# A Fourier transform along the tokens, split into even and odd tokens

**Profile.** How to read it: one execution, slowest core, us unless ns; L and a number is a source line. 1 busy time by engine, 2 the same in 40 slices (tenths; PEclk the granted TensorE clock), 3 DMA queues, 4 the chain that set the end, 5 groups by cost and what they waited for, 6 DMA issues and landing times.

```text
span 2141.9 us, 21409 instructions
## 1 busy us (share of the span) xinstructions
PE 1962.6 (92%) x8674; PEld 1470.8 (69%) x8674; DVE 1243.3 (58%) x1432; ACT 840.9 (39%) x1092; POOL 210.5 (10%) x113
## 2 busy tenths in 40 slices
PE   6999978788999999895699999999986999999998
PEld 1444548776566666773488888888865888876786
DVE  1249868941111111547688989898974275894335
ACT  3221135321010110253487878888764322324310
POOL 0100015100000000001211211111210000300003
PEclk9999999889899999996799999999996999999999
DMA  7312030621110112235699999999975111111221
GB/s 278 124 43 79 0 101 1 209 89 59 40 40 20 59 40 75 84 150 202 225 366 389 391 401 378 404 390 400 387 261 180 40 40 40 40 40 40 102 95 79
DMA packets 104212, 341.68 MB, mean 160 GB/s; under 512 B 9201, under 2 KB 42965, under 8 KB 79538
## 3 DMA queue, kind: packets, MB, share of 16 engines
q1 hardware_dynamic: 93266, 313.48, 38.4%
q0 software_dynamic: 4608, 16.78, 3.1%
q10 hardware_dynamic: 6240, 10.05, 1.3%
HBM read 314.84 MB, written 25.21 MB: 159 GB/s over the span
## 4 chain that ended last, share of the span: by engine, by line
PE 69%; DVE 10%; ACT 3%; DMA 2%; issue 2%; ACTq 0%; DVEq 0%
PE bank L916 7%; PE bank L918 7%; PE bank L917 7%; PE bank L796 5%; PE bank L959 4%; PE bank L960 4%; PE bank L961 4%; PE bank L693 3%; PE bank L694 3%; PE bank L695 3%; DVE expert_w_lo L1860 2%; PE bank L1100 2%; PE bank L1102 2%; PE bank L1101 2%; PE bank L838 1%
## 5 line engine op out<-in xcount | busy, mean ns | idle before, releaser
L1860 DVE TENSOR_TENSOR expert_w_lo<-wslot,expert_w_hi 128x2048 fp32r<-128x2048 f32 x188 | 422.1, 2283 | 18.5 <-ACT expert_w_hi L1354 18.2
L1354 ACT CAST expert_w_hi<-wslot 128x2048 fp32r<-128x2048 f32 x192 | 358.5, 1913 | 42.9 <-DMA wslot<-in_experts 42.5
L916 PE MATMUL bank<-expert_w_hi,expert_xT_hi 128*128 128x512 f32 x512 | 202.0, 394 | 5.4 <-DVE expert_xT_lo L1864 5.4
L918 PE MATMUL bank<-expert_w_hi,expert_xT_lo 128*128 128x512 f32 x512 | 200.4, 392 | 0.0
L917 PE MATMUL bank<-expert_w_lo,expert_xT_hi 128*128 128x512 f32 x512 | 200.2, 391 | 0.0
L959 PE MATMUL bank<-XFT_hi,block_w_hi 128*128 128x512 f32 x416 | 170.9, 411 | 5.1 <-DVE block_w_lo L1901 3.7
L960 PE MATMUL bank<-XFT_lo,block_w_hi 128*128 128x512 f32 x416 | 166.2, 400 | 0.0
L961 PE MATMUL bank<-XFT_hi,block_w_lo 128*128 128x512 f32 x416 | 166.1, 399 | 0.0
L693 PE MATMUL bank<-XT_hi,slot_part 128*128 128x512 f32 x320 | 132.9, 415 | 1.5 <-DVE FT L1769 1.5
L694 PE MATMUL bank<-XT_lo,slot_part 128*128 128x512 f32 x320 | 126.5, 395 | 0.0
L695 PE MATMUL bank<-XT_hi,slot_part 128*128 128x512 f32 x320 | 126.5, 395 | 0.0
(11 more groups left out here) (413 smaller groups left out, 3684.1 us busy)
## 6 DMA issues: line engine op xcount, KB each, us to landing
wslot<-in_experts SPq DMA_DIRECT2D x192, 1024.0 KB, 10.2
wslot<-in_w_in SPq DMA_DIRECT2D x26, 1024.0 KB, 5.2
wslot<-in_w_ada SPq DMA_DIRECT2D x4, 2048.0 KB, 14.1
FT<-in_w_ada SPq DMA_DIRECT2D x8, 1024.0 KB, 6.6
wslot<-in_w_in SPq DMA_DIRECT2D x3, 2048.0 KB, 13.5
x_rows<-in_x SPq DMA_DIRECT2D x8, 512.0 KB, 12.6
H<-in_w_ada SPq DMA_DIRECT2D x4, 1024.0 KB, 5.4
wslot<-ld_rows SPq DMA_DIRECT2D x2, 2048.0 KB, 9.2
```

The source lines that it names most:

```text
L916: pe.matmul(bank[:, :], x_hi[:, kk, :], t.e_hi[r][:, k, :], start=kk == 0, stop=False)
L918: mm = pe.matmul(bank[:, :], x_lo[:, kk, :], t.e_hi[r][:, k, :], start=False, stop=kk == KD - 1)
L1354: ac.copy(t.e_hi[r][:, :, :], e_raw[r]).then_inc(*up("e_hi", n))
L1860: ve.tensor_tensor(t.e_lo[r][:, :, :], e_raw[r], t.e_hi[r][:, :, :].bitcast(F32), ALU.subtract).then_inc(*up("e_lo", n))
```

**Old kernel.**

- time, median of 3 runs: 2143.95 us (2143.63 to 2146.61)
- the profiled execution's own time: 2143.2 us
- its span in the trace: 2141.9 us
- TensorE matmul (PE), busy: 1962.6 us, 92%
- VectorE (DVE), busy: 1243.3 us, 58%
- ScalarE (ACT), busy: 840.9 us, 39%
- PE's share of the chain that ended last: 69%

**Task.**

```python
def branch_merge(p, h_m, w_fourier, w_mlstm, w_out):
    b, l, _ = p.shape
    u = p[..., OFF_F:OFF_QK].astype(jnp.float32).reshape(b, l, N_FG, FG)
    fu = jnp.fft.fft2(u, axes=(1, 3), norm='ortho').real.astype(p.dtype).reshape(b, l, D_F)
    y_f = fu @ w_fourier
    hm = h_m.transpose(0, 2, 1, 3).reshape(b, l, D_M).astype(p.dtype)
    y_m = (jax.nn.sigmoid(p[..., OFF_O:OFF_G]) * hm) @ w_mlstm
    gates = jax.nn.sigmoid(p[..., OFF_BR:])
    merged = gates[..., :D_MODEL] * y_f + gates[..., D_MODEL:] * y_m
    return merged @ w_out
```

**Patch.** The token sums are taken over even and odd tokens apart, for outputs 0 to 256 only (`QT_` = 257 columns). With P = Pe + Po and Q = Qe + Qo, the outputs 0 to 256 are (Pe + Po) - (Qe + Qo) and their mirror images are (Pe + Po) + (Qe + Qo); the outputs around 512 come from Pe - Po and Qe - Qo. The tables shrink to 257 columns and are stored by partition. The blocks of the channels' part take every second token (`dft_tokens`), and they go pair by pair. The waits for the tables move behind that part, the wait for the last output moves behind the first two gate products, and the products with one column are gone.

```diff
+QT_ = T // 4 + 1
-    TC, TS = (t.half[n].rearrange("p (k n) -> p k n", k=4) for n in (4, 5))
+    TC, TS = (t.half[n][:, 0:4 * QT_].rearrange("p (k n) -> p k n", k=4) for n in (4, 5))
+    from_uT = lambda n: t.uT[:, :, :].rearrange("p h n -> p (h n)")[:, n * QT_:(n + 1) * QT_]
+    pos, qos = ([from_uT(2 * n + m) for n in range(2)] for m in range(2))
+    sum_p, diff_p, sum_q, diff_q = (from_uT(4 + n) for n in range(4))
+    dft_tokens = lambda nt: slice(256 * (nt % 2) + nt // 2, 256 * (nt % 2) + 256, 2)
...
 sync_program
-        sp.dma_start(TS, C["dft_sin"].rearrange("(k p) n -> p k n", p=P)).then_inc(*landed("half5", "sin"))
-        sp.wait_ge(*at("ft5", 3))
+        sp.dma_start(TS, C["dft_sin"]).then_inc(*landed("half5", "sin"))
+        sp.wait_ge(*at("qe_filled", 3))
...
 tensor_program
-        pe.wait_ge(*at("folded", 3))
         pe.wait_ge(*at("dft"))
-        pe.wait_ge(*at("half4", "cos"))
-        pe.wait_ge(*at("half5", "sin"))
-        for nt in range(4):
-            for pair in range(2):
-                i = 2 * nt + pair
+        for pair in range(2):
+            pe.wait_ge(*at("folded", 2 * pair + 1))
+            for nt in range(4):
+                i = 4 * pair + nt
...
-                        mm = pe.matmul(psum[b][:, o:o + P], src[:, 2 * pair + gi, blocks(nt)], t.cs[:, blocks(part)], start=True, stop=True)
+                        mm = pe.matmul(psum[b][:, o:o + P], src[:, 2 * pair + gi, dft_tokens(nt)], t.cs[:, blocks(part)], start=True, stop=True)
...
+        pe.wait_ge(*at("half4", "cos"))
+        pe.wait_ge(*at("half5", "sin"))
         pe.wait_ge(*at("aa_ac"))
         pe.wait_ge(*at("aa_ve"))
         pe.wait_ge(*at("a5"))
         for gi in range(NH):
-            for nt in range(4):
-                mm = pe.matmul(psum[bq][:, :], AA[:, nt, gi, P:2 * P], TS[:, nt, :], start=nt == 0, stop=nt == 3)
-            mm.then_inc(*up("q_filled", gi))
-            for nt in range(4):
-                pe.matmul(psum[bp][:, :], AA[:, nt, gi, 0:P], TC[:, nt, :], start=nt == 0, stop=False)
-            pe.matmul(psum[bp][:, :], t.A5[0:1, blocks(gi)], t.alt[0:1, :], start=False, stop=True)
-            for nt in range(4):
-                pe.matmul(psum[b5][:, 0:1], AA[:, nt, gi, 0:P], t.altc[:, 0:1], start=nt == 0, stop=False)
-            pe.matmul(psum[b5][:, 0:1], t.A5[0:1, blocks(gi)], t.alt[0:1, 0:1], start=False, stop=True).then_inc(*up("p_filled", gi))
-        pe.wait_ge(*at("ft5", 3))
+            for name, until, table, part, odd in (("po", ("pos", gi), TC, 0, 1), ("qo", ("qos", gi), TS, 1, 1), ("pe", ("diff_p", gi), TC, 0, 0), ("qe", ("diff_q", gi), TS, 1, 0)):
+                b, free = take((name, gi), until)
+                pe.wait_ge(*free)
+                o = psum[b][:, 0:QT_]
+                for nt in (2 * odd, 2 * odd + 1):
+                    mm = pe.matmul(o, AA[:, nt, gi, blocks(part)], table[:, nt, :], start=nt % 2 == 0, stop=nt % 2 == 1 and name != "pe")
+                if name == "pe":
+                    mm = pe.matmul(o, t.A5[0:1, blocks(gi)], t.alt[0:1, 0:QT_], start=False, stop=True)
+                mm.then_inc(*up(f"{name}_filled", gi))
...
             if n % 4 == 0:
                 pe.wait_ge(*at(f"half{4 + group % 2}", "y", group, 1))
+            if n == 0:
+                pe.wait_ge(*at("ft", 3))
...
 scalar_program
         for gi in range(NH):
-            if gi:
-                ac.wait_ge(*at("ft", gi - 1))
-            ac.wait_ge(*at("q_filled", gi))
-            ac.copy(Qs, filled("q", gi)[:, :]).then_inc(*up("qs", gi))
-        ac.wait_ge(*at("ft", 3))
+            if gi > 1:
+                ac.wait_ge(*at("diff_q", gi - 2))
+            ac.wait_ge(*at("po_filled", gi))
+            ac.copy(pos[gi % 2], filled("po", gi)[:, 0:QT_]).then_inc(*up("pos", gi))
+            ac.wait_ge(*at("qo_filled", gi))
+            ac.copy(qos[gi % 2], filled("qo", gi)[:, 0:QT_]).then_inc(*up("qos", gi))
...
 vector_program
         for gi in range(NH):
-            ve.wait_ge(*at("qs", gi))
-            ve.wait_ge(*at("p_filled", gi))
-            bank = filled("p", gi)
-            ve.tensor_tensor(t.FT[:, gi, 0:512], bank[:, :], Qs, ALU.subtract)
-            ve.tensor_tensor(t.FT[:, gi, T - 1:512:-1], bank[:, 1:512], Qs[:, 1:512], ALU.add).then_inc(*up("ft", gi))
-            ve.tensor_copy(t.FT[:, gi, 512:513], filled("p5", gi)[:, 0:1]).then_inc(*up("ft5", gi))
+            if gi:
+                ve.wait_ge(*at("ft", gi - 1))
+            ve.wait_ge(*at("pos", gi))
+            ve.wait_ge(*at("pe_filled", gi))
+            even = filled("pe", gi)[:, 0:QT_]
+            ve.tensor_tensor(sum_p, even, pos[gi % 2], ALU.add)
+            ve.tensor_tensor(diff_p, even, pos[gi % 2], ALU.subtract).then_inc(*up("diff_p", gi))
+            ve.wait_ge(*at("qos", gi))
+            ve.wait_ge(*at("qe_filled", gi))
+            even = filled("qe", gi)[:, 0:QT_]
+            ve.tensor_tensor(sum_q, even, qos[gi % 2], ALU.add)
+            settle(ve.tensor_tensor(diff_q, even, qos[gi % 2], ALU.subtract), "diff_q", gi)
+            q = T // 4
+            ve.tensor_tensor(t.FT[:, gi, 0:q + 1], sum_p, sum_q, ALU.subtract)
+            ve.tensor_tensor(t.FT[:, gi, T - 1:3 * q - 1:-1], sum_p[:, 1:q + 1], sum_q[:, 1:q + 1], ALU.add)
+            ve.tensor_tensor(t.FT[:, gi, 2 * q:q:-1], diff_p[:, 0:q], diff_q[:, 0:q], ALU.add)
+            ve.tensor_tensor(t.FT[:, gi, 2 * q + 1:3 * q], diff_p[:, 1:q], diff_q[:, 1:q], ALU.subtract).then_inc(*up("ft", gi))
```

More of the change, by code:

```diff
@@ L66 @@
 KINDS = {
-    "filled": "ada gates v qk ga1 o ga2 mod2 u aa a5 q p bg by out k2 v2 b2 pw yc out2 mix lt",
+    "filled": "ada gates v qk ga1 o ga2 mod2 u aa a5 po qo pe qe bg by out k2 v2 b2 pw yc out2 mix lt",
     "turned": "params rows packed h xn af mem top x hid xf sgw",
@@ L77 @@
 KIND_OF = {f"{what}_{kind}": kind for kind, names in KINDS.items() for what in names.split()}
-KIND_OF |= {name: "evacuated" for name in "gate_rows v_rows xt_ac ot u aa_ac a5 qs memt k2 v2 lt vg yd yc apT xn_evac dg xa ba u2 xc q2".split()}
+KIND_OF |= {name: "evacuated" for name in "gate_rows v_rows xt_ac ot u aa_ac a5 pos qos memt k2 v2 lt vg yd yc apT xn_evac dg xa ba u2 xc q2".split()}
 KIND_OF |= {name: "squares" for name in "squares squares2 squares3 csquares".split()}
@@ L84 @@
 KIND_OF |= {name: "scan_ve" for name in "kw p h cell h_gated".split()}
-KIND_OF |= {name: "fourier_ve" for name in "folded aa_ve ft ft5".split()}
+KIND_OF |= {name: "fourier_ve" for name in "folded aa_ve diff_p diff_q ft".split()}
 KIND_OF |= {name: "router_ve" for name in "af_sub af top_list top".split()}
@@ L235, in place @@
     t.alt = sb("alternating", [1, 512])
-    t.altc = sb("alternating_col", [P, 1])
     t.A5 = sb("along_channels_512", [1, NH * P])
@@ L340, in build @@
     UE, UO = (t.FT[:, 2 * n:2 * n + 2, :].rearrange("p a (b n) -> p (a b) n", b=2) for n in range(2))
-    TC, TS = (t.half[n].rearrange("p (k n) -> p k n", k=4) for n in (4, 5))
+    TC, TS = (t.half[n][:, 0:4 * QT_].rearrange("p (k n) -> p k n", k=4) for n in (4, 5))
[3 more added lines that the diff above has]
+    dft_tokens = lambda nt: slice(256 * (nt % 2) + nt // 2, 256 * (nt % 2) + 256, 2)
     AA = t.H[:, :, :].rearrange("p a (b c) -> p (a b c)", b=1).rearrange("p (t g n) -> p t g n", t=4, g=NH)
-    Qs = t.K2T[:, :, :].rearrange("p a n -> p (a n)")
     MG_a = t.H[:, :, :].rearrange("p (k a) b -> p k (a b)", k=4)
@@ L499, in sync_program @@
         sp.dma_start(t.alt[:, :], C["alternating"]).then_inc(*landed("dft", 1))
-        sp.dma_start(t.altc[:, :], C["alternating"][:, 0:P].rearrange("a p -> p a")).then_inc(*landed("dft", 2))
         sp.wait_ge(*at("u_filled", 1, 1))
-        sp.dma_start(TC, C["dft_cos"].rearrange("(k p) n -> p k n", p=P)).then_inc(*landed("half4", "cos"))
+        sp.dma_start(TC, C["dft_cos"]).then_inc(*landed("half4", "cos"))
         sp.dma_start(cols256(t.half[0]), w_in[:, :, OFF_BR + D:OFF_BR + D + 256]).then_inc(*landed("half0", "m", 0))
         sp.wait_ge(*at("u_filled", 3, 1))
-        sp.dma_start(TS, C["dft_sin"].rearrange("(k p) n -> p k n", p=P)).then_inc(*landed("half5", "sin"))
-        sp.wait_ge(*at("ft5", 3))
+        sp.dma_start(TS, C["dft_sin"]).then_inc(*landed("half5", "sin"))
+        sp.wait_ge(*at("qe_filled", 3))
         for group in range(4):
@@ L1260, in scalar_program @@
         for i in range(0, 8, 2):
-            nt, pair = i // 2, i % 2
+            pair, nt = i // 4, i % 4
             ac.wait_ge(*at("aa_filled", i))
@@ L1265, in scalar_program @@
         ac.copy(t.A5[:, :], filled("a5")[0:1, :]).then_inc(*up("a5"))
+        ac.wait_ge(*at("folded", 3))
         for gi in range(NH):
-            if gi:
-                ac.wait_ge(*at("ft", gi - 1))
-            ac.wait_ge(*at("q_filled", gi))
-            ac.copy(Qs, filled("q", gi)[:, :]).then_inc(*up("qs", gi))
-        ac.wait_ge(*at("ft", 3))
+            if gi > 1:
[4 more added lines that the diff above has]
```

(16 more changed lines are left out.)

**Forecast.** The prediction took TensorE as the chain where the change acts. Its savings, 34 us up to the gates plus 2.5 us of clock, summed to about 36.5 us (2107.5); with 1.5 us allowed for low clock, 2109 us, range 2103 to 2119.

**Outcome.** Run time went down by 1.6%.

The changed kernel takes 2109.64 us (median of 4 runs, 2105.83 to 2112.21) against 2143.79 us for the kernel before (median of 4): a ratio of 0.9838, with a 95% interval of 0.9819 to 0.9856, so 34.2 us less. The prediction was 2109 us.

The account below looks back on a forecast made before the run.

Parts of the forecast that it names:

- TensorE is the chain, so what the stage loses reaches the end: Span from last projection (510.5 us) to gates (570 us): nothing works beside TensorE, so its loss should reach the end.
- The wait for the table goes, and the channel products take 7.2 us: Before the token sums: the 5.2 us sine-table wait goes; channel products take about 7.2 us, not 9.65.
- a doubling in its worst case: Strongest way to slower: strided weight loads double, +12 us, one of three terms together giving about 2156 us; slower 0.01.
- Token sums by columns: 0.215 us a record, with some loss at the one-row product 4.1 us a group, 16.4 us in all: Token sums: 257 columns cost about 0.215 us against 0.429 for 512; four groups take 16.4 us where 41 stood.
- VectorE's eight operations stay hidden: Token sums: some 0.42 us each, 3.4 us a group, under TensorE's 4.1; the last group's under the gate products.
- The one-column products lower the clock in the loop: Token sums: clock full before them (3.67 us), lower after (5.33 us for the same eight records); these products are gone.
- The gates gain 2.5 us of clock: Gates' start, at a granted clock of 0.81 before, should gain another 2.5 us.
- 1.5 us for a low clock at the start of the loop: Start of the token-sum loop: an allowance of 1.5 us for a low clock, set against the sum of about 36.5 us.

**Why the prediction was right.**

The main cause is that TensorE, which carries the chain through the Fourier stage, got less to do along the tokens: the token sums went from 41.1 to 17.4 us, 23.7 of the 35.5 us that the stage lost. The new sums under the old order and the old waits took 2121.0 us, and the new order and waits with the old sums 2127.9 us: 24.2 and 17.3 us less than the kernel before, which took 2145.2 us beside them. In the stage, by one trace of each, that is 26.1 and 13.5 us, and 35.5 together. The 4 us that they share are what each takes away by itself: 1.7 us of the table's wait, one slow start of the sums (1.7 us at a lowered clock), and some lowered clock elsewhere.

The stage, from the end of the last projection to the first branch product:

| | before, us | after, us | less, us |
|---|---|---|---|
| wait for the sine table | 5.5 | 0 | 5.5 |
| channel products | 9.65 | 7.53 | 2.1 |
| token 512 and its copy | 1.8 | 1.8 | 0 |
| token sums | 41.1 | 17.4 | 23.7 |
| wait of the gates for VectorE | 1.5 | 0 | 1.5 |
| first two gate products | 13.7 | 10.9 | 2.8 |
| sum | 73.2 | 37.7 | 35.5 |

- *TensorE is the chain, so what the stage loses reaches the end.* Right: 35.5 us in the stage, 34.2 us between the medians, with an interval of 31 to 39 us.
- *The wait for the table goes, and the channel products take 7.2 us.* Right in kind. They started without a wait and took 7.53 us. With neighbouring tokens in a block, in the old kernel with only the new order and waits, they took 7.14 us, also at full clock: the 0.4 us are the price of taking every second token as weights, which the forecast had only as a doubling in its worst case.
- *Token sums by columns: 0.215 us a record, with some loss at the one-row product 4.1 us a group, 16.4 us in all.* The price by columns was right: records of 257 columns follow each other by 0.217 us. The loss was sized too low. Four starts around each one-row product come about 0.1 us late, 0.4 us a group where the forecast had 0.2, so a group took 4.30 us and the four, with 0.2 us at the loop's start, 17.4. With 256 columns, or with the tables' rows at another distance, it was the same. The profile of the kernel before had this loss too: its two records of the one-row product took 1.05 us, two full ones 0.86.
- *Of the 23.7 us, the columns are not all.* Products with 257 columns for 512 gave 13.4 us (28.3 us at full clock to 14.9), the one-column products that are gone 5.2 us (four times 1.29), the shorter one-row products 1.7 us, and two slow starts 3.4 us (5.33 to 3.63 us for eight records, twice).
- *VectorE's eight operations stay hidden.* Right: 0.42 to 0.43 us each, 3.3 us from the first's start to the last's end in a period of 4.3, and the last group's under the gates. With the new sums but the wait for VectorE put back ahead of the gates, they cost 2.4 us of waiting and 1.7 us of lowered clock.
- *The one-column products lower the clock in the loop.* True of the old loop: without them the granted clock was 1.00 through all four groups, the two slow starts were gone, and the kernel took 2136.4 us, 8.8 less. But they don't do it each time: the clock fell behind two of the first three groups in the kernel before, and behind one of three with only the order and the waits changed. Put back into the new loop, with full products between them and a shorter one-row product, they cost 5.2 us in the stage and no clock; which of the differences spares it wasn't tested.
- *The gates gain 2.5 us of clock.* They gained 2.8 us. The forecast names no cause but the one-column products; the traces show that TensorE's idle 1.5 us ahead of the gates has the larger share. With that wait moved and the old one-column products still right ahead, the gates ran at a granted 1.00 and took 11.1 us instead of 13.7. With the wait kept and the products gone, they began at 0.76 and took 12.8. So either change helps, and by one trace of each the wait is worth more.
- *1.5 us for a low clock at the start of the loop.* It wasn't needed: the granted clock was 1.00 from 508 us on.

The Trainium skill, page "TensorE: Matmul & The Clock Gate", section "HAM oscillation — how this bites in real kernels", describes a matmul kernel whose waits for DMA between pieces of work let the clock fall, so that each next piece starts at the lower clock. The traces agree: behind the table's wait of 3.8 us the channel products began at a granted 0.63 in the kernel with the new sums under the old order and waits, and had 1.00 in the changed kernel, where there is no wait.

The errors nearly cancel: the sums took 1.0 us and the channel products 0.3 us more than forecast, the allowance of 1.5 us for the clock wasn't used. The stage's 35.5 us against a forecast 36.5 less 1.5 is closer than the terms are, and that part of the hit is luck.

**What to carry to other kernels.**

Where one engine is the chain, price a change by its records in that stage, and price unlike records from rows of their own. Halving a long record's price was right to 1% here for records behind their like; the records at a one-row product cost more, and a mean over both hides which of them. Count the waits beside the arithmetic, too. A table that lands behind other work and a consumer that is asked for two products later took 9.4 us off the stage on top of the new sums. The waits of 1.5 us and more were paid twice, as waiting and as a lowered clock after it; the idle 0.9 us for the copy of token 512 in the changed kernel was followed by a clock of 1.00.

**What the runs showed of the hardware that was not expected.**

- In the kernel before, the granted clock was 0.50 from 568.6 us, as TensorE's idle 1.5 us began behind one-row and one-column products, to 575.3 us, well into the gates. With the same products and no idle stretch the gates had 1.00; with the idle stretch and no one-column products the clock fell after it, and was low for a shorter time (0.76 on average from 563 to 570 us). One trace of each shows this.
- A stretch of 2.3 us of one-row and one-column products, in which TensorE was never idle, was followed by a slow start (granted 0.67 for 5.2 us) in two of three groups in the kernel before, and in one of three with only the order and the waits changed. One-row products alone (1.05 us, with the one-column products left out) and one-column products apart from them (1.1 us, put back into the changed kernel) were followed by none. What decides between the groups wasn't settled.

```profile
536.80:542.00 5.20, 5.20 (x9) 2.20 (x9) 1.35 (x3) 0.00 (x0) 0.00 (x0) 0.67 0.00 0
...
559.00:562.60 3.60, 3.60 (x10) 1.69 (x10) 1.35 (x3) 0.00 (x0) 0.00 (x0) 1.00 0.00 0
...
568.60:575.30 6.70, 5.32 (x13) 4.16 (x14) 1.33 (x3) 0.00 (x0) 0.00 (x0) 0.50 0.65 213
```

These are three stretches of the kernel before: the sums after the first and the third group, and the idle stretch with the gates' start.

- From start to start, fp32 records behind their like lie 0.429 us apart at 512 columns, 0.217 at 257 and 0.112 at 128 (7.14 us for 64). At two cycles of 2.4 GHz a column, which the 512 columns show to 1%, that is 2 to 5 ns above the columns' own time. Around a product with one row, four starts come about 0.1 us late, at 512 columns and at 257.
- Taking every second token as weights made a record of 128 columns cost 0.118 us instead of 0.112 at full clock.
